# Weight generation of an expert FFN woven with the next block's mixer, by a coroutine and a new stopping rule

### What does this kernel compute?

```python
n = rms_norm(h, norm_mix)
h = h + hybrid_mixer(n, ...)       # gated short conv + gated linear recurrence
n = rms_norm(h, norm_ffn)
h = h + peer(n, ...)
return rms_norm(h, norm_final)

def hybrid_mixer(n, ...):
    proj = n @ w_in                # 1024 -> 7680 columns
    a_x, a_b, a_c, r_x, r_y, g_a, g_b = jnp.split(proj, SPLITS, axis=-1)
    y_a = (a_b * causal_depthwise_conv(a_c * a_x, conv_a_w)) @ w_out_a
    r_c = causal_depthwise_conv(r_x, rnn_conv_w) + rnn_conv_b
    r_h = rg_lru(r_c, w_rg, b_rg, w_ig, b_ig, lru_lambda)
    y_b = (gelu(r_y) * r_h) @ w_out_b
    return (sigmoid(g_a) * y_a + sigmoid(g_b) * y_b) @ w_o

def chunk(xc):                     # peer: 8 heads, 16 of 16384 experts each
    q = (xc @ w_q).reshape(128, 8, 2, 128)
    s1, s2 = scores against 128 sub-keys each
    v1, i1 = top_k(s1, 16); v2, i2 = top_k(s2, 16)
    top_s, pos = top_k(v1[..., :, None] + v2[..., None, :], 16)
    g = softmax(top_s)
    act = gelu(einsum('thkd,td->thk', expert_u[idx], xc))
    return einsum('thk,thkd->td', g * act, expert_v[idx])
```

### What does the change do?

- wgen of a block is emitted together with the beginning of the next block's mixer: the coroutine is started before wgen, and wgen calls `hook` after each of its 16 groups of 16 tokens.
- The one-hots and `wsm` now lie in `G1` and `G2` alone, so that `sA`, `sB` and `sC` are free for the mixer. Before the mixer writes `G1` (the gates), a loop gives control back until wgen has ended.
- The adding of `xbuf` into PSUM (`preadd`) moves out of dense, ahead of wgen, since the next mixer overwrites `xbuf`.
- The hook has a new stopping rule, for wgen and dense alike: the limit is computed anew before each step, from the later of the estimated times of TensorE and VectorE, with up to 300 steps where there were 200.

```diff
--- before.py
+++ after.py
@@ -360,11 +360,12 @@
     T16 = carve_at(o, [128, 8, 16], F32); o += 512
     assert o <= oE
     SMALL = [bf("sC"), bf("sD")]
-    Loh = [carve_at(oG1, [128, 16, 128], BF16), carve_at(oG2 + 4096, [128, 16, 128], BF16)]
-    R1oh = [carve_at(oG1 + 4096, [128, 16, 128], BF16), carve_at(oA, [128, 16, 128], BF16)]
-    Roh = [carve_at(oG2, [128, 16, 128], BF16), carve_at(oA + 4096, [128, 16, 128], BF16)]
-    wsm = carve_at(oC, [128, 2, 128], F32)
-    wzs = carve_at(oC + 1024, [128, 16], F32)
+    Loh = [carve_at(oG1, [128, 16, 128], BF16), carve_at(oG2, [128, 16, 128], BF16)]
+    Roh = [carve_at(oG1 + 4096, [128, 16, 128], BF16), carve_at(oG2 + 4096, [128, 16, 128], BF16)]
+    wsm = carve_at(oG2 + 8192, [128, 2, 128], F32)
+    wzs = carve_at(oG2 + 8192 + 1024, [128, 16], F32)
+    g12_free = [True]
+    blocked = [False]
 
     ps = nc.alloc_psum_tensor("ps", [128, 8, 512], F32).ap()
     PSB = [bf("psb%d" % i) for i in range(8)]
@@ -607,6 +608,11 @@
                 out=bs.sA[:, n0:n0 + 5, 0:TB], in0=g1,
                 in1=par[:, P_RCB + n0:P_RCB + n0 + 5].unsqueeze(2).to_broadcast([128, 5, TB]), op=ALU.add),
                 reads=[bs.b("G1"), bf("par")], writes=[bs.b("sA")], n=1280)
+        co_ = co_box[0]
+        while not g12_free[0] and co_ is not None and threading.current_thread() is co_.thread:
+            blocked[0] = True
+            co_.tick()
+        blocked[0] = False
         for n in range(RC):
             b = next_ps()
             pso = ps[:, b, 0:TB]
@@ -839,9 +845,10 @@
                 f.op("dve", lambda e, q=q: e.tensor_reduce(out=smis[:, s, q, :], in_=Sx.rearrange("p (j a) -> p j a", a=16),
                                                            axis=AX.X, op=ALU.add), reads=SxB, writes=[bf("smis")], n=2048)
 
-    def wgen(blk):
-        PAR = [bf("G1"), bf("G2"), bf("sA"), bf("sB"), bf("sC")]
-        CH = [bf("Loh0"), bf("Loh1"), bf("R1oh0"), bf("R1oh1"), bf("Roh0"), bf("Roh1"), bf("wsm")]
+    def wgen(blk, hook=lambda: None):
+        g12_free[0] = False
+        PAR = [bf("G1"), bf("G2")]
+        CH = [bf("Loh0"), bf("Loh1"), bf("Roh0"), bf("Roh1"), bf("wsm")]
         for nm in ("Loh0", "Loh1", "Roh0", "Roh1"):
             bf(nm).waw_ok = True
         f.op("pool", lambda e: e.memset(dummy[:, 0:1], 0.0), writes=PAR + CH + [bf("dummy")])
@@ -892,12 +899,11 @@
                 f.op("act", lambda e, b=b, tq=tq: e.activation(
                     out=Wb[:, :, tq:tq + 4], in_=ps[:, b, :].rearrange("p (t i) -> p i t", t=4), func=AF.Copy),
                     reads=[PSB[b]], writes=[bf("Wb")], n=512)
+            hook()
         f.op("pool", lambda e: e.memset(dummy[:, 0:1], 0.0), writes=CH + PAR + [bf("dummy")])
-
-    def dense(blk, hook):
-        n2c, n2b = n2T[blk % 2], bf("n2T%d" % (blk % 2))
-        NGRP = 64
-        SKEW = 3
+        g12_free[0] = True
+
+    def preadd(blk):
         for s in range(NSUB):
             for dh in range(2):
                 b = s * 2 + dh
@@ -907,6 +913,11 @@
                         ps[:, b, kk * 128:(kk + 1) * 128], xbuf[:, kc, s * 128:(s + 1) * 128], ident,
                         start=(kk == 0), stop=False), reads=[bf("xbuf"), bf("ident")], writes=[PSB[b]],
                         sig=(s == NSUB - 1 and dh == 1 and kk == 3), n=512)
+
+    def dense(blk, hook):
+        n2c, n2b = n2T[blk % 2], bf("n2T%d" % (blk % 2))
+        NGRP = 64
+        SKEW = 3
 
         def load_u(g):
             i = g % 3
@@ -986,16 +997,10 @@
     f.dma(kt_s[:, 0:1024], k1_b, reads=[bf("k1_b")], writes=[bf("kt_s")])
     f.dma(kt_s[:, 1024:2048], k2_b, reads=[bf("k2_b")], writes=[bf("kt_s")])
     mixer(0, cur)
-    if stop == 2:
-        return finish()
     select(0)
-    if stop == 3:
-        return finish()
-    wgen(0)
-    if stop == 4:
-        return finish()
     for blk in range(NBLK):
         nxt = blk + 1
+        preadd(blk)
         if nxt < NBLK and stop > 10:
             ncur = 1 - cur
 
@@ -1004,29 +1009,33 @@
                 select(nxt)
             co = Co(stage1)
             co_box[0] = co
+
             def hook():
-                lim = f.vt["pe"] + 1.0
                 cnt = 0
                 f.last_start = 0.0
-                while cnt < 200 and f.last_start <= lim:
+                while cnt < 300:
+                    lim = max(f.vt["pe"], f.vt["dve"]) + 1.0
+                    if f.last_start > lim:
+                        break
                     cnt += 1
                     f.last_start = 0.0
                     if not co.step():
                         break
-                    lim = max(lim, 0.0)
+                    if blocked[0]:
+                        break
+            wgen(blk, hook)
             dense(blk, hook)
             while co.step():
                 pass
             co_box[0] = None
-            wgen(nxt)
             cur = ncur
         else:
+            wgen(blk)
             dense(blk, lambda: None)
             if nxt < NBLK:
                 cur = 1 - cur
                 mixer(nxt, cur)
                 select(nxt)
-                wgen(nxt)
         if stop == 5:
             return finish()
```

### What did one profiled run look like?

How to read it: one execution, slowest core, us unless ns; L and a number is a source line. 1 busy time by engine, 2 the same in 40 slices (tenths; PEclk the granted TensorE clock), 3 DMA queues, 4 the chain that set the end, 5 groups by cost and what they waited for, 6 DMA issues and landing times.

```text
span 11530.0 us, 158085 instructions; the slowest of 8 cores (11340.8 to 11530.0 us)
## 1 busy us (share of the span) xinstructions
PE 6750.1 (59%) x45152; PEld 4605.3 (40%) x45152; DVE 5142.2 (45%) x15748; ACT 3153.0 (27%) x6785; POOL 1637.1 (14%) x2212
## 2 busy tenths in 40 slices
PE   1222235747474756666574747474766668484859
PEld 1111123535253534444453525353544445353535
DVE  2444445362627263544445362727253443526270
ACT  1444312222222223222222222222222222222222
POOL 0000000201111111112020201111111202011112
PEclk7555667969696878888786969696868768676768
DMA  7568123626262645545463626263645546262636
GB/s 113 77 86 117 46 72 108 214 88 206 90 209 96 197 133 169 166 154 181 125 199 104 220 83 212 90 207 100 191 143 161 174 126 198 95 198 87 199 103 229
DMA packets 1386475, 1661.69 MB, mean 144 GB/s; under 512 B 48016, under 2 KB 982160, under 8 KB 1384208
## 3 DMA queue, kind: packets, MB, share of 16 engines
q1 hardware_dynamic: 1314304, 1556.54, 42.5%
q0 software_dynamic: 71328, 95.03, 6.3%
HBM read 1729.63 MB, written 111.80 MB: 160 GB/s over the span
## 4 chain that ended last, share of the span: by engine, by line
DVE 37%; PE 31%; DMA 17%; ACT 8%; issue 6%; DVEq 1%; ACTq 0%; SPq 0%; POOL 0%; POOLq 0%
PE ps L487 10%; DMA wring<-w_in_b 9%; PE ps L927 9%; PE ps L942 8%; DVE arena L880 8%; DVE arena L877 6%; DVE arena L588 2%; DVE arena L792 1%; DMA w_in_b<-w_in 1%; DVE arena L836 1%; ACT arena L629 1%; DVE smis L839 1%; ACT arena L633 1%; DVE arena L832 1%; DVE arena L795 1%
## 5 line engine op out<-in xcount | busy, mean ns | idle before, releaser
L927 PE MATMUL ps<-n2T,uring 128*128 128x256 bf16 x16384 | 2345.8, 292 | 365.4 <-ACT gA L930 351.5
L932 POOL TENSOR_TENSOR Mb<-gA,Wb 128x256 bf16<-128x256 bf16 x2048 | 1564.8, 767 | 5551.4 <-ACT gA L930 4113.4
L942 PE MATMUL ps<-vring,Mb 128*128 128x512 bf16 x8192 | 2285.1, 406 | 0.0
L927 PEld LDWEIGHTS ps<-n2T,uring 128*128 128x128 bf16 x16384 | 1698.4, 104 | 890.1 <-issue 490.9
L930 ACT ACTIVATE gA<-ps 128x256 bf16<-128x256 f32 x2048 | 780.8, 384 | 3843.9 <-PE ps L927 3760.7
L487 PE MATMUL ps<-nT,wring 128*128 128x260 bf16 (+1 forms) x7680 | 1053.5, 286 | 579.2 <-DMA wring<-w_in_b 421.1
L880 DVE TENSOR_SCALAR arena<-iota_bf,idxT 128x128 bf16<-128x128 bf16 x4096 | 1231.0, 301 | 0.0
L888 PE MATMUL ps<-arena 128*128 128x128 bf16 x4096 | 558.6, 303 | 1079.0 <-DVE arena L877 848.3
L487 PEld LDWEIGHTS ps<-nT,wring 128*128 128x128 bf16 x7680 | 756.5, 102 | 911.0 <-issue 723.8
L942 PEld LDWEIGHTS ps<-vring,Mb 128*128 128x128 bf16 x8192 | 849.2, 104 | 640.8 <-issue 233.2
L877 DVE TENSOR_SCALAR arena<-iota_bf,idxT 128x128 bf16<-128x128 bf16 x4096 | 982.8, 240 | 36.3 <-ACT idxT L869 36.3
(11 more groups left out here) (147 smaller groups left out, 6632.6 us busy)
## 6 DMA issues: line engine op xcount, KB each, us to landing
uring<-ut_bt SPq DMA_DIRECT2D x1024, 512.0 KB, 5.4
vring<-v_b SPq DMA_DIRECT2D x1024, 512.0 KB, 5.2
wring<-w_in_b SPq DMA_DIRECT2D x480, 512.0 KB, 5.1
wring<-w_q_b SPq DMA_DIRECT2D x128, 512.0 KB, 5.1
wring<-w_ob_b SPq DMA_DIRECT2D x64, 640.0 KB, 5.8
ut_bt<-UT POOLq DMA_DIRECT2D x32, 1024.0 KB, 10.7
v_b<-V POOLq DMA_DIRECT2D x16, 2048.0 KB, 18.8
wring<-w_oa_b SPq DMA_DIRECT2D x64, 512.0 KB, 4.9
```

The lines of the kernel that those rows point to most:

```text
L927: f.op("pe", lambda e, k=k: e.matmul(pso, uring[i][:, k, cl * 128:(cl + 1) * 128], n2c[:, k, :], start=(k == 0), stop=(k == KC - 1)), read ...
L932: f.op("pool", lambda e: e.tensor_tensor(out=Mb[c % 6], in0=gA[c % 4], in1=Wb[:, c, :], op=ALU.mult), reads=[bf("gA%d" % (c % 4)), bf("Wb" ...
L942: f.op("pe", lambda e, s=s, dh=dh, b=b: e.matmul(ps[:, b, :], Mb[c % 6][:, s * 128:(s + 1) * 128], vring[i][:, cl, dh * 512:(dh + 1) * 512 ...
```

### How fast was the old version?

| what | value |
|---|---|
| time, median of 3 (lowest to highest) | 11636.31 us (11576.39 to 11687.43) |
| the profiled execution | 11531.08 us |
| its span on the slowest core (of 11340.8 to 11530.0 us) | 11530.0 us |
| busy: PE (matmul) | 6750.1 us, 59% |
| busy: DVE (VectorE) | 5142.2 us, 45% |
| busy: ACT (ScalarE) | 3153.0 us, 27% |
| busy: POOL (GpSimd) | 1637.1 us, 14% |
| chain that ended last | DVE 37%, PE 31%, DMA 17%, ACT 8%, issue 6% |

### Faster or slower?

The edit cost 6.5% of the run time.

The changed kernel takes 12356.1 us (median of 9 runs, 12234.91 to 12605.55) against 11641.06 us for the kernel before (10 runs, 11576.39 to 11777.16). The ratio on record is 1.0651, 95% interval 1.0535 to 1.0768 (the two medians alone give 1.061). The profiled execution has a span of 12297.1 us on its slowest core, 767 us more than before.

The account below looks back on a forecast made before the run. TensorE bounds dense, VectorE select's tail and weight generation; 104 + 109 + 129 + 60 + 265 + 8 = 675 us, with slipped-in chunks 665, 39 more in each of 15 periods: 12,220 us, range 11,950 to 12,550.

Parts of the forecast that it names:

- first half of select: Select's first half, in a lump in dense: TensorE and ScalarE wait through it instead of doing experts; 60 us of a block.
- The rule never stops at a TensorE or VectorE step: In the new hook, a TensorE or VectorE step raises the limit itself and never ends the loop; no size given.
- The lumps run at their serial price: The mixer costs what it takes alone in block 0: projections 124 us, gates to scores 129, first half of select 60.
- weight generation with the projections: Weight generation stays 104 us; projections up to the gates add 109 us, some 15 us of their 124 hiding in it.
- gates to scores: The mixer from the gates to the scores, emitted in one or two dense hooks: 129 us, its price in block 0.
- bare dense: Dense stage with nothing woven in: 265 us, its length in the last block; the second half of select hides under it.
- preadd and output: Adding xbuf into PSUM and the output add: 8 us of a block.
- chunks of experts that slip in: Some 10 us of expert chunks slipping in, taking the block from 675 to 665 us.
- the sentence on the lumps: Behind lumps, VectorE waits for projections in weight generation; TensorE and ScalarE wait through select's first half in dense. No separate sizes.
- The strongest way to the other side: Estimates break the lumps, projections fill TensorE's idle weight-generation time, select ends inside dense: 510 us period, 9,900 us; faster 0.08.

### Why was the prediction right, and where its sizes were off?

The main cause: under the new stopping rule single calls of the hook emit hundreds of the mixer's and select's instructions in a lump, and the lump with select in dense, where TensorE then waits in its in-order queue for the first half of select on VectorE, costs more than all that the change gains. The changed kernel took 12356.1 us against 11641.06 us (ratio 1.0651). With the new rule kept, except that select stops by TensorE's estimated time alone, the kernel took 11417.75 us where the kernel before took 11486.54 us on the same chip (ratio 0.9885, interval 0.9749 to 1.0022). A block fell from 659.8 us (the changed kernel's first five, whose dense stage had nearly the full TensorE clock) to 617.2 us, and TensorE's wait for the score banks from 954 to 278 us over the run.

**The rule never stops at a TensorE or VectorE step.** The prediction read this from the code: such a step moves the engine's estimated time, and with it the limit. Right. In the changed program the 480 matmuls of the projections before the gates follow each other inside weight generation, and 208, and then 128 + 32, stand together at the start of dense.

**The lumps run at their serial price.** The prediction priced the mixer by block 0, where it runs alone. For a block of the changed kernel, from the end of one weight generation to the end of the next:

| term | predicted, us | one block, us |
|---|---|---|
| weight generation with the projections | 104 + 109 = 213 | 39 + 133 + 68 = 240 |
| gates to scores | 129 | 84 + 47 = 131 |
| first half of select | 60 | 60 |
| bare dense | 265 | 215 |
| preadd and output | 8 | 15 |
| chunks of experts that slip in | -10 | (in the terms above) |
| sum | 665 | 661 |

The two middle terms held within 2 us. Two were off, and that they nearly cancel here is luck. The lump with weight generation is 27 us longer than 104 + 109. Bare dense is 50 us shorter: the 265 us came from the last block, where the granted clock was 0.84, and in this block it was 1.00. In nine of the 14 blocks with a mixer the clock in dense was lower (243 to 253 us where it is 220 at 0.99), the two errors did not cancel, and the block took 687.0 us. The mean is 677.3 us, 12 us above the sum.

So the total came out well in part by its clock. On the dies with the highest clock the change costs 568 us, 38 us in each of 15 blocks, where +39 us and +590 us were forecast. The medians differ by 715 us: the slowest core of the changed kernel's executions had a mean clock of 0.709 to 0.756, where its highest-clock dies had 0.77, and the prediction said nothing of that. Either way the time is inside the range.

**Where the loss lies: the sentence on the lumps gave equal weight to both, and that was wrong.** The prediction named VectorE waiting for projections in weight generation beside TensorE waiting for select in dense. Only the second is a loss. With the old rule put back in dense alone, a block takes 598.6 us; with the old rule in both places, 598.1 us. On the dies with the highest clock the first is even 4 us per block faster. The lump in weight generation makes that stage 115 us longer (247 against 132 us) and dense 105 us shorter (344 against 449 us): the projections have to run somewhere, and in dense, where TensorE is the bound, they cost about as much. The new rule in dense costs, on the dies with the highest clock, (11,964 - 10,978) / 15 = 66 us per block (677.3 - 598.6 = 78.7 us between the profiled executions, of which the lower clock of the first is a part). Two waits of TensorE add up to about that. For the first half of select it waits 954 us over the run against 246 us with the old rule in dense, 47 us per block. For the exponentials of the recurrence, behind which a projection's results stand in ScalarE's queue, it waits 382 us against 25 us, 24 us per block. The first was taken away by itself, and gave (11,964 - 11,304) / 15 = 44 us. The second was not taken away by itself; with the old rule in all of dense a block is 22 us faster than with select alone stopped by TensorE's time, which fits it, but the old rule spreads all the mixer's other steps as well.

**The strongest way to the other side**, projections that fill TensorE's idle share of weight generation and a select that ends inside dense (a block of 510 us), did not come. Even with the old rule only 96 of the mixer's matmuls get into weight generation, and the gain is 27 us per block (625.6 to 598.1; 24 us at the highest clock). What shrank is select's tail: 17 chunks of experts stand after the last scores where 5 did, and the stretch between dense and weight generation fell from 57 to 22 us. Against it, weight generation grew from 104 to 132 us. The rest of the gain was not taken apart. Whether an even weave of all 480 matmuls over weight generation would come near 510 us was not tried.

**The early start inside weight generation changes next to nothing under this rule.** With the new rule in dense alone and nothing woven into weight generation, a block took 658.3 us with the full clock in dense (213 us for the bare stage), against 659.8 us for the changed kernel's blocks at a like clock; the highest-clock times are 11,949 and 11,964 us.

Not settled: the new rule differs from the old in three things, the limit computed anew before each step, VectorE's time in it, and up to 300 steps instead of 200. For select, taking VectorE's time out was enough to spread it again, with the other two still in place. Which of the three makes the lumps of the mixer was not tested.

### What carries over to other kernels?

A cooperative emitter that stops by an estimated time must measure that time against the engine whose queue it is filling. If the steps it emits move the limit themselves, the loop hardly ever ends, and in-order queues turn the order of emission into stalls. Read the emitted order of the bound engine before anything else: a run of hundreds of foreign instructions in its queue tells where the stall will be, and the serial length of that work, taken from a stretch where it ran alone, tells its price. And ask of a lump whether it stands before work that was ready (select in dense, a loss of 44 us per block) or merely moves work that had to be done (projections in weight generation, no loss). Last, before two traces are subtracted from each other, compare a stage that is the same in both: here 17.5 us of a block (677.3 against 659.8) were clock.

### What was not expected of the hardware?

The same dense stage, all experts with TensorE busy throughout, took 265 us in the last block of the kernel before (granted clock 0.84) and 215 us in a middle block of the changed one (1.00). Two stretches of one core of the changed kernel show the same:

```profile
4823.00:5038.00 215.00, 215.00 (x1483) 144.73 (x1481) 47.77 (x112) 47.42 (x124) 93.13 (x126) 1.00 0.90 294
...
12031.00:12282.00 251.00, 250.80 (x1532) 160.44 (x1531) 0.00 (x0) 51.06 (x131) 85.46 (x129) 0.87 0.77 258
```

The first is 215 us at 1.00, the second 251 us at 0.87, with DMA at 258 instead of 294 GB/s. The second has 1532 matmuls where the first has 1483. An estimate from these numbers, 215 x 1532 / 1483 / 0.87 = 255 us, is above the 251 us measured, so the clock and the few more matmuls explain the difference, and DMA, which moved 294 GB/s in the first, was not the bound in the second. TensorE was busy without a break in both, so its own idleness within the stretch did not lower the clock in the second; what did was not tested. The number of cores in dense does not seem to decide it alone: with the new rule in dense alone and nothing woven into weight generation, all four cores of one die had TensorE busy for 189 to 190 us of the same 190 us, each counted from its own start, at a clock of 1.00:

```profile
core 4: us, PE busy (x) PEld busy (x) DVE busy (x) ACT busy (x) POOL busy (x), PEclk, DMA share, GB/s
4830.00:5020.00 190.00, 190.00 (x1316) 128.52 (x1314) 39.17 (x77) 41.75 (x109) 83.86 (x110) 1.00 0.94 304
...
4830.00:5020.00 190.00, 190.00 (x1316) 128.31 (x1314) 34.95 (x59) 41.86 (x109) 83.87 (x110) 1.00 0.92 299
...
4830.00:5020.00 190.00, 188.74 (x1292) 128.52 (x1315) 45.59 (x100) 41.86 (x109) 83.45 (x110) 1.00 0.95 303
...
4830.00:5020.00 190.00, 190.00 (x1314) 128.43 (x1313) 36.99 (x68) 42.08 (x110) 84.18 (x109) 1.00 0.90 301
```
